# Six seven-product pairs in place of four in each down-projection, laid out two by two

### What does this kernel compute?

```python
def swiglu(x, w_gu, w_down):
    g, u = jnp.split(x @ w_gu, 2, axis=-1)
    return (jax.nn.silu(g) * u) @ w_down          # w_down: 2816 x 1024

for i in range(2):
    h = h + 0.5 * swiglu(rmsnorm(h, ffn1_norm[i]), ffn1_w_gu[i], ffn1_w_down[i])
    ...                                           # a state-space mixer, or attention
    h = h + 0.5 * swiglu(rmsnorm(h, ffn2_norm[i]), ffn2_w_gu[i], ffn2_w_down[i])
    ...
```

### What was edited?

```diff
-PAIRS = 4
+PAIRS = 6
+SUMS_AFTER = {("mixed", 0): (1,), ("down", 1, 0): (2, 3), ("down", 0, 1): (4, 5)}
...
     for j in range(pairs):
         order.append(("pair", j))
-        if others:
+        if others and j % 2:
             order.append(("rest", others.pop(0)))
...
     def dTlo(c):
-        return mem["dTlo"][:, c, :, :]
+        return mem["dTloA"][:, c, :, :] if c < 5 else mem["dTloB"][:, c - 5, :, :]
...
             while V.ready < min(m, len(plan.tiles)):
                 n = V.ready
                 V.ready += 1
-                if labels[n][0] == "paired":
+                kind, i, *x = labels[n] if len(labels[n]) > 1 else (labels[n][0], None)
+                if kind == "paired" and x == [0]:
                     sums(n)
                 V.wait_ge(*at("w_hi", n))
                 tt(wsplit("wlo", n), wsource(n), f(wsplit("whi", n)), ALU.subtract).then_inc(*sig("w_lo", n))
+                for j in SUMS_AFTER.get((kind, *x), ()):
+                    sums(tile["paired", i, j])
...
-    put("dTlo", [P, PAIRS, 3, P], F32R, z + 56 * 1024)
+    put("dTloA", [P, 5, 3, P], F32R, z + 56 * 1024)
+    put("dTloB", [P, PAIRS - 5, 3, P], F32R, z + 72 * 1024)
```

### What does the profiler show before the change?

How to read it: one execution, slowest core, us unless ns; L and a number is a source line. 1 busy time by engine, 2 the same in 40 slices (tenths; PEclk the granted TensorE clock), 3 DMA queues, 4 the chain that set the end, 5 groups by cost and what they waited for, 6 DMA issues and landing times.

```text
span 1665.9 us, 23294 instructions
## 1 busy us (share of the span) xinstructions
PE 1656.2 (99%) x9318; PEld 1416.9 (85%) x9318; DVE 1161.5 (70%) x1501; ACT 941.9 (57%) x1364; POOL 125.4 (8%) x135
## 2 busy tenths in 40 slices
PE   9999999999999999999999999999999999999998
PEld 7888899999788888888888778888889999988886
DVE  5657878999966568765687767567855577776643
ACT  6545567777865445754456666545653556564532
POOL 1000000000111000010007401000000000000000
PEclk9999999999999999999999999999999999999999
DMA  9654677676566646666477336654655533465551
GB/s 310 194 177 164 192 184 211 179 192 212 156 194 198 195 155 207 195 181 194 159 224 247 114 109 208 189 184 162 219 182 164 165 102 127 155 210 179 177 187 66
DMA packets 244234, 300.58 MB, mean 180 GB/s; under 512 B 9504, under 2 KB 175776, under 8 KB 244128
## 3 DMA queue, kind: packets, MB, share of 16 engines
q1 hardware_dynamic: 238480, 289.26, 55.0%
q10 hardware_dynamic: 5648, 9.85, 2.3%
HBM read 297.96 MB, written 1.11 MB: 180 GB/s over the span
## 4 chain that ended last, share of the span: by engine, by line
PE 97%; DVE 1%; DMA 1%; SPq 0%; issue 0%; ACT 0%; POOL 0%; POOLq 0%; ACTq 0%
PE bank L626 94%; PE bank L629 4%; DMA raw<-in_ffn_w_gu 1%; SPq L592 0%; DVE wlo L2135 0%; DVE rTlo L2138 0%; DVE h L2138 0%; ACT whi L1547 0%; SPq L595 0%; ACT rThi L1547 0%; POOL st L2807 0%; DVE xn L2205 0%; ACT xn L1544 0%; ACT xn L1547 0%; POOLq L3005 0%
## 5 line engine op out<-in xcount | busy, mean ns | idle before, releaser
L2135 DVE TENSOR_TENSOR wlo<-raw,whi 128x2048 fp32r<-128x2048 f32 (+2 forms) x284 | 612.9, 2163 | 232.5 <-ACT whi L1547 232.5
L1547 ACT ACTIVATE whi<-raw 128x2048 fp32r<-128x2048 f32 (+2 forms) x284 | 511.9, 1810 | 167.2 <-PE bank L626 162.0
L626 PE MATMUL bank<-whi,hThi 128*128 128x512 f32 x1056 | 420.7, 398 | 0.3 <-DVE wlo L2135 0.3
L626 PE MATMUL bank<-wlo,hThi 128*128 128x512 f32 x1056 | 412.1, 390 | 0.4 <-DVE wlo L2135 0.4
L626 PE MATMUL bank<-whi,hTlo 128*128 128x512 f32 x1056 | 397.0, 391 | 0.0
L626 PE MATMUL bank<-hThi,whi 128*128 128x256 f32 x888 | 253.4, 285 | 0.0
L626 PE MATMUL bank<-hThi,wlo 128*128 128x256 f32 x888 | 251.2, 283 | 0.0
L626 PE MATMUL bank<-hTlo,whi 128*128 128x256 f32 x888 | 251.2, 283 | 0.0
L626 PEld LDWEIGHTS bank<-whi,hThi 128*128 128x128 f32 x1056 | 198.6, 188 | 45.2 <-issue 6.8
L626 PEld LDWEIGHTS bank<-whi,hTlo 128*128 128x128 f32 x1056 | 198.5, 188 | 42.4
L626 PEld LDWEIGHTS bank<-wlo,hThi 128*128 128x128 f32 x1056 | 198.8, 188 | 40.2 <-DVE wlo L2135 1.5
(11 more groups left out here) (248 smaller groups left out, 2159.8 us busy)
## 6 DMA issues: line engine op xcount, KB each, us to landing
raw<-in_ffn_w_gu SPq DMA_DIRECT2D x172, 512.0 KB, 4.8
raw<-in_w_in SPq DMA_DIRECT2D x30, 1024.0 KB, 5.3
raw<-in_ffn_w_down SPq DMA_DIRECT2D x24, 1024.0 KB, 5.1
raw<-in_ffn_w_down SPq DMA_DIRECT2D x40, 512.0 KB, 4.0
raw<-in_ssd_w_in SPq DMA_DIRECT2D x16, 1024.0 KB, 5.7
raw<-in_ssd_w_in SPq DMA_DIRECT2D x32, 512.0 KB, 5.7
raw<-in_w_up SPq DMA_DIRECT2D x16, 1024.0 KB, 5.4
raw<-in_w_down SPq DMA_DIRECT2D x16, 1024.0 KB, 5.0
```

Of the source, the lines that this page charges most:

```text
L626: return T.e.matmul(out, lhsT, rhs, start=start, stop=stop, skip_group_check=skip)
L1547: return e.activation(out, in_, ACT.Identity, **kw)
L2135: return e.tensor_tensor(out, a, b, op)
```

### What were the times without the change?

| what | value |
| --- | --- |
| time, median of 3 runs | 1667.59 us (1667.54 to 1667.8) |
| profiled execution, its own time | 1667.66 us |
| its span | 1665.9 us |
| TensorE matmul busy | 1656.2 us (99%) |
| VectorE busy | 1161.5 us (70%) |
| ScalarE busy | 941.9 us (57%) |
| GpSimd busy | 125.4 us (8%) |
| DMA, mean over the span | 180 GB/s |
| granted TensorE clock | 0.999 of full speed |

### Did it help?

Slower: a run takes 0.81% more time than it did.

The changed kernel takes 1680.74 us (median of 5 runs, 1680.25 to 1683.39), the kernel before 1667.74 us (5 runs). The ratio is 1.0081, with a 95% interval of 1.0071 to 1.0092: slower by 0.8%, 13.0 us. In a second set of runs the changed kernel took 1683.16 us (4 runs, 1680.41 to 1684.66) against 1667.65, ratio 1.009 (1.0077 to 1.0104). The forecast was slower, 1677 us, with a range up to 1680.5.

What follows compares the result with a forecast made beforehand. TensorE was taken to bound the kernel, with VectorE paying for the change: about 3.7 us of waits a layer against 1.36 won, a loss of 2.4, 9.6 in four layers, giving 1677 us, range 1673 to 1680.5.

Steps and rivals of the forecast that it cites:

- 24 matmuls of 0.227 us start to start, 5.4 us: TensorE, four layers: two more pairs in each, 21 matmuls for 24 per pair, take away 24 matmuls, 5.4 us.
- the 0.7 us in the list of waits: TensorE's idle time before matmuls waiting for weights, put at 0.7 us in the whole span of the kernel before.
- Two pairs and a classic tile: Down-projection: VectorE needs 15.3 us against TensorE's 15.0, then 14.3 against 12.3 where the classic tile has half the rows.
- The waits were forecast at 0.2, 1.1, 0.15, 2.0 and 0.2 us: One layer: last activation's low part 0.2, pair 2 1.1, its mixed tile 0.15, pair 4 2.0, its mixed tile 0.2.
- A layer was to lose 2.4 us: Each of four layers: about 3.7 us of waits against 1.36 won, a loss of 2.4, 9.6 in all.
- The sum of waits less the win: TensorE in each layer: about 3.7 us of waits against 1.36 us won by fewer matmuls, 2.4 us lost.
- The strongest other way: VectorE's lead at each layer's start suffices, TensorE never waits, 5.4 us won, 1662 us; faster had chance 0.07.

### Why the prediction had the direction and the waits right, and came out too low

The main cause of the slowdown: two pairs now follow each other without a classic tile between them, and VectorE takes longer for a pair (6.55 us) than TensorE (4.77 us). Where VectorE makes the weight sums of two pairs (5.2 us) in front of the low part that TensorE needs next, TensorE stands still, for 1.2 us at the third pair and 2.2 us at the fifth in each of four layers. With the sums cut to 8 columns an operation these waits are gone and the kernel takes 1662.18 us, 5.8 less than the kernel before and 18.6 less than the changed one.

- **The win was put at 24 matmuls of 0.227 us start to start, 5.4 us, and not by the listed 0.39 us: held.** With the sums cut to 8 columns 5.8 us were won. The down-projection of a layer became 1.53 us shorter; 6 x 0.227 is 1.36, a wait of 0.28 us that the kernel before has at its second classic tile is gone as well, and about 0.1 us is lost in front of the residual's first transposes. The prediction had missed that wait: it took the 0.7 us in the list of waits for all the time that TensorE waits for weights, and the list doesn't show this one.
- **Two pairs and a classic tile cost VectorE more than TensorE takes for them (15.3 us against 15.0, then 14.3 against 12.3), so VectorE falls behind: held.** With four pairs in the same layout, two by two, the kernel took 1673.91 us, 5.9 more than with a classic tile behind each pair; the layout costs by itself. With the sums of each pair back in front of its own tile the six pairs took 1682.6 us: the waits moved to other tiles, 0.4 to 0.5 us at four of the six mixed ones among them, and grew from 3.8 to 4.6 us a layer. VectorE's amount of work in a run of pairs decides; the place of the sums only settles which tiles wait.
- **The waits were forecast at 0.2, 1.1, 0.15, 2.0 and 0.2 us in a layer, 3.7 in all: close.** Measured in the first layer, as start to start less 0.227: 0.18, 1.23, 0.09, 2.19 and 0.09 us, 3.8 in all.
- **A layer was to lose 2.4 us: mis-sized, it lost 2.75 with the clock at full speed.** Left out was the restart: the second matmul after a wait starts 0.31 us after the first, not 0.227, and there are five waits a layer, 0.4 us. The rest nearly cancels: the waits came out 0.1 us larger, a slightly slower pace of the matmuls after a restart and the later start of the residual's transposes cost 0.1 us each, and the 0.28 us wait of the kernel before, 0.36 with its restart, is gone. Over four layers that is 11.0 us in place of 9.6, and the kernel with useless matmuls in the two long waits, whose clock never fell in the layers, shows 11.2 (1679.2 against 1667.97).
- **The sum of waits less the win had no term for the clock, which was taken to be full throughout: the step that failed.** Behind the longer wait the granted clock fell to half for about 3.4 us in three layers of one profiled execution and in all four of another. There the matmuls start 0.42 us apart, and the down-projection takes 49.4 us in place of 48.1: 1.3 us more. Without a fall about 1679 us would be left, inside the forecast's range; the median of 1680.74, just over its upper end of 1680.5, is about one fall more (an estimate from the time, as no trace of that execution was kept), and the 1683.16 of a second set of runs about three, as in the traced execution of 1683.39 us. How many layers fall differs from one execution to the next: three of the nine times of the changed kernel lie inside the range, so it is in part luck on which side of the upper end the median came to lie. With both waits filled with useless matmuls no layer had the fall; with only the shorter wait filled, all four did.

The Trainium skill's page "TensorE: Matmul & The Clock Gate" (section "What's actually happening") describes an array clock with two states, 1.2 GHz when idle and 2.4 GHz when busy. The trace agrees on the two levels: in windows of 1 us the granted clock is 1.0 or 0.5 but for those in which it changes, and matmuls start 0.227 or 0.42 us apart.

The strongest other way that the prediction named, that VectorE's lead suffices and 1662 us result, didn't come about; the kernel with nearly no sums shows that this is just what the change would have given had VectorE's work been free.

### What carries over to other kernels?

Before TensorE's work is cut at another engine's expense, add up that engine's operations for each run of tiles, start to start, against TensorE's time for the same tiles: an engine that is busy 70% in the mean can be short in the one stage that counts, and its order of work tells which tile will wait. Price a matmul by the distance of starts; the listed duration would have overstated the win here by 1.7 times. Where TensorE will stand still for about 2 us, count the slower stretch behind it too; a row of 40 slices doesn't show it and the mean clock of the span (0.995) hardly does, windows of 14 us do.

### What did the runs show of the hardware that was not expected?

- A stop of TensorE of 2.2 us by starts (2.0 in the list of waits) was followed by about 3.4 us at half the granted clock in most layers, but not in all: three of four in one execution of the changed kernel, four of four in another, and four of four with the first wait filled, 11 of 12 in all. Behind stops of up to 1.2 us no such stretch was seen in the 4 layers of the kernel with four pairs laid out two by two, nor behind stops of up to 1.4 us in the 4 layers of the one with the sums at their own tile, which stops more often and for 4.6 us a layer in all.
- The fall costs 1.3 to 1.4 us a layer.
- After each wait for the pairs' weights at full clock, even one of 0.09 us, the second matmul starts 0.30 to 0.31 us behind the first, where 0.227 is the rule in the same timeline.
